# A hybrid decoder block on one core: gated units made by VectorE between convolution taps, and the attention output with tokens on partitions

## The chip, the core and the metric

The kernel runs on one core of one Trainium2 chip. The metric is the device time of one execution in microseconds. Five engines work at once, each on its own queue of instructions: TensorE (PE in the profile, its weight loads PEld), VectorE (DVE), ScalarE (ACT), GpSimd (POOL) and SyncE (SP), which issues nearly all transfers. They are ordered by semaphores that the kernel sets by hand. SBUF holds 128 partitions; PSUM has 8 banks of 128 x 512 f32.

## What is computed

One decoder block over 512 tokens and 16 meta tokens of width 1024, all in f32:

```python
hn = rmsnorm(h, norm1_g[i]);  proj = hn @ w_in[i]
q, k, v, og, dlow, glu, gates = split(proj)
log_a = log_sigmoid(dlow @ w_decay_up[i] + b_decay[i]) / 16
o = gla_chunked(q * 128**-0.5, k, v, log_a)               # 4 heads, dk 128, dv 256
o = o * rsqrt(mean(o * o, axis=-1) + EPS)                 # per token and head
branch_a = (o * gla_norm_g[i]) * silu(og)
u_val, u_gate = split(glu, 2);  u = u_val * sigmoid(u_gate)
u = causal depthwise conv of width 31 over u, + conv_b
branch_b = silu(layernorm(u, conv_ln_g[i], conv_ln_b[i])) @ w_pw2[i]
g_a, g_b = split(sigmoid(gates + b_gate[i]), 2)
h = h + (g_a * branch_a + g_b * branch_b) @ w_out[i]
h = h + hier_moe(rmsnorm(h, norm2_g[i]), ...)             # 64 experts of width 512, two per token
return rmsnorm(h, final_norm_g)[:, N_META:, :]
```

## The kernel before, in words

Activations stand with channels on partitions and tokens along the free axis (hnT, 8 blocks of 128 channels by 528 tokens). The weights of w_in, w_pw2 and w_out come in 18 chunks of 512 columns through a ring of three.

TensorE's order up to the experts is fixed by hand. First x is turned and the first norm applied. Then come the "pairs" (proj528, L554): a block of 128 output channels for all 528 tokens, in two PSUM banks, four pairs in turn (next_pair waits for pair_free). The pairs are eight value blocks and eight gate blocks of the gated units by turns, the low-rank step of the decay, a key block, four decay steps (L600) and three more key blocks. ScalarE takes them: for unit c it copies the value half into glu_t[c % 2] (L976) and puts tanh of half the gate into glu_t[2 + c % 2] (L979); GpSimd multiplies the two and adds the value (L1181 to L1183) into U, and counts u_ready. For the decay, ScalarE makes four steps (L999 to L1004) and GpSimd adds two of their results (L1187).

VectorE runs the convolution as 31 taps on each of 8 channel blocks, two blocks at a time (L1378 to L1389): one tensor_scalar, then 30 scalar_tensor_tensor a block, all on its own queue in that order. GpSimd sums the blocks (L1194).

Next TensorE makes queries and values in blocks of 512 columns, one bank each (proj512, L620, and L637). While it does, VectorE scans the decay (L1395) and centres the convolution by a mean that TensorE makes with a matmul (L644); ScalarE squares (L1036), GpSimd sums the squares (L1200), and a matmul makes the variance (L653).

Then 24 blocks follow (NSLOT), one proj512 each: eight gates of the attention, eight blocks of og, eight gates of the convolution. Behind each block TensorE runs the attention tasks of that slot. Per chunk c of 128 tokens they are: seven levels ("lv") and the diagonal ("diag") of the scores, each through PSUM bank 4 or 5; the output "o" (banks 6 and 7); "kd" and the update of the state "S"; and the norm of the output, in two steps. The output stands with value channels on partitions (16 matmuls at L707 and L708). VectorE copies it (L1488), GpSimd squares it (L1230), TensorE sums over partitions ("ss", L689), VectorE and GpSimd make the reciprocal root, VectorE spreads it on four diagonals (L1411), TensorE broadcasts it by a matmul with ones ("bc", L692), and VectorE multiplies o by it, by the norm weight, and the gates GT by the result (L1467 to L1473). The exponents that a level needs are made by VectorE (L1443), ScalarE (L1055) and GpSimd (L1219, L1220) from E, a ring of six. A list of tasks, dealt out to the slots from slot 3 on, sets the order on every engine: VectorE makes the differences of slot b and then takes the scores of slot b - 1; ScalarE and GpSimd go through the tasks of slot b before they empty the bank of block b.

Behind the 24 blocks come the convolution's projection (8 blocks, L620 from 516.59 us on), w_out (L749), the router, and 64 experts of three 2 MB weights each, streamed by SyncE through ten slots.

## Time and profile before

| | us |
|---|---|
| median of 3 runs | 1635.76 (1635.27 to 1637.58) |
| profiled execution | 1636.13 |
| its span | 1634.4 |
| TensorE busy | 1426.1 (87%) |
| VectorE busy | 510.5 (31%) |
| ScalarE busy | 178.5 (11%) |
| GpSimd busy | 310.8 (19%) |
| mean granted clock of TensorE | 0.984 |

The page of the profile gives busy times and groups of instructions over the whole span; the shares are averages over stages with different limits. In its rows a matmul in f32 is two records, so "x16" at L620 is one block of eight matmuls. Times count from the first instruction. "[2.32 <-ACTq L989]" behind a row is the idle time of the engine ahead of it and what ended it.

### The profile page before, as it was taken

To read this page: it belongs to the slowest core of one execution; us is meant where nothing else is said; L and a number is where in the kernel's file an instruction comes from. 1 tells how busy PE (TensorE), PEld (TensorE's weight loads), DVE (VectorE), ACT (ScalarE), POOL (GpSimd) and SP (SyncE) were. 2 spreads that over 40 slices of the span, in tenths; PEclk is the share of its full clock that TensorE was granted. 3 is DMA by queue.
4 is the path that set the end of the run, shared out by engine and by line. 5 is a ranking of instruction groups with operands and counts; after the bars stand their busy time and mean duration, and the time that the engine had idled before them with its cause. 6 is when DMAs were issued, how large, how long until landed. Compare 5 with 4: busy or idle time off the path is not lost.

```text
span 1634.4 us, 18487 instructions
## 1 busy us (share of the span) xinstructions
PE 1426.1 (87%) x7942; PEld 825.7 (51%) x7942; DVE 510.5 (31%) x906; ACT 178.5 (11%) x328; POOL 310.8 (19%) x260
## 2 busy tenths in 40 slices
PE   8999999999989999999987887887787787787786
PEld 7887544455555446655444444444444444444442
DVE  2789993545543215511111111111111111111114
ACT  3003212211110002000000000000000000000001
POOL 2587203433430000111110010010010010001000
PEclk9999999899999999999999999999999999999999
DMA  6214121111112644999999999999999999999974
GB/s 216 86 70 155 58 97 52 52 52 53 52 52 65 252 167 178 383 419 425 424 424 425 424 424 425 425 425 425 424 426 424 426 424 425 426 425 425 424 317 182
DMA packets 72449, 467.97 MB, mean 286 GB/s; under 512 B 15004, under 2 KB 23512, under 8 KB 48303
## 3 DMA queue, kind: packets, MB, share of 16 engines
q1 hardware_dynamic: 62351, 456.38, 68.0%
q0 software_dynamic: 10000, 10.40, 1.8%
q8 instruction: 63, 1.03, 0.3%
q14 instruction: 19, 0.16, 0.0%
q10 hardware_dynamic: 16, 0.00, 0.0%
HBM read 466.33 MB, written 24.64 MB: 300 GB/s over the span
## 4 chain that ended last, share of the span: by engine, by line
PE 46%; DMA 46%; POOL 3%; DVE 3%; issue 1%; ACT 0%; POOLq 0%; DVEq 0%; ACTq 0%
DMA arena<-w_ed 20%; PE PS L620 15%; DMA arena<-w_eg 15%; DMA arena<-w_eu 12%; PE PS L842 7%; PE PS L554 6%; PE PS L749 3%; PE PS L637 3%; PE PS L857 3%; POOL arena L1181 2%; PE PS L680 2%; PE PS L530 1%; PE PS L713 1%; PE PS L707 0%; PE PS L938 0%
## 5 line engine op out<-in xcount | busy, mean ns | idle before, releaser
L842 PE MATMUL PS<-arena 128*64 128x256 f32 x4096 | 499.6, 395 | 100.7 <-DMA arena<-w_eg 79.9
L842 PEld LDWEIGHTS PS<-arena 128*64 128x64 f32 x4096 | 305.2, 136 | 296.5 <-issue 133.5
L857 PE MATMUL PS<-arena 128*64 128x512 f32 x1024 | 233.2, 596 | 62.6 <-DMA arena<-w_ed 62.6
L620 PE MATMUL PS<-arena 128*128 128x512 f32 x576 | 256.4, 602 | 0.7 <-ACT arena L985 0.7
L1772 DVE COPY arena<-PS 128x256 f32<-128x256 f32 x64 | 27.1, 424 | 536.7 <-PE PS L851 536.5
L1258 POOL DMA_INDIRECT y_rows<-arena,to_rows x62 | 61.9, 999 | 679.1 <-ACT arena L1112 670.4
L620 PEld LDWEIGHTS PS<-arena 128*128 128x128 f32 x576 | 109.7, 193 | 133.3 <-issue 131.3
L857 PEld LDWEIGHTS PS<-arena 128*64 128x64 f32 x1024 | 79.3, 136 | 188.2 <-issue 185.1
L1384 DVE SCALAR_TENSOR_TENSOR arena<-arena 128x512 f32<-128x512 f32 x240 | 169.0, 779 | 0.0
L554 PE MATMUL PS<-arena 128*128 128x264 f32 x608 | 136.0, 386 | 1.2 <-ACTq L1001 1.2
L554 PEld LDWEIGHTS PS<-arena 128*128 128x128 f32 x608 | 115.3, 190 | 21.6 <-ACTq L1001 1.7
L1709 DVE SCALAR_TENSOR_TENSOR arena<-arena,PS 128x256 f32<-128x256 f32 x64 | 26.9, 421 | 242.5 <-ACT arena L1119 242.5
L1119 ACT ACTIVATE arena<-PS 128x256 f32<-128x256 f32 x64 | 24.5, 383 | 622.9 <-PE PS L842 622.9
L1181 POOL TENSOR_TENSOR arena<-arena 128x528 f32<-128x528 f32 x8 | 75.0, 9376 | 49.2 <-ACT arena L979 49.2
L1112 ACT ACTIVATE arena<-PS 128x512 f32<-128x512 f32 x64 | 38.2, 597 | 272.0 <-PE PS L857 265.7
L1250 POOL DMA_INDIRECT arena<-hn_rows,idx_pair x31 | 32.6, 1050 | 159.0 <-PE PS L833 135.2
L749 PE MATMUL PS<-arena 128*128 128x512 f32 x128 | 56.2, 594 | 1.7 <-DVEq L1524 1.7
L637 PE MATMUL PS<-arena 128*128 128x512 f32 x128 | 55.8, 594 | 0.0
L1172 POOL TENSOR_TENSOR arena<-arena 128x1 f32<-128x1 f32 (+2 forms) x18 | 12.3, 682 | 177.8 <-DVE arena L1530 135.4
L1776 DVE TENSOR_TENSOR arena<-PS,arena 128x1024 f32<-128x1024 f32 x31 | 38.0, 1224 | 14.3 <-PE PS L833 14.1
L637 PEld LDWEIGHTS PS<-arena 128*128 128x128 f32 x128 | 24.2, 190 | 31.3 <-issue 30.5
L1459 DVE COPY_PREDICATED arena<-masks,PS 128x512 f32<-128x512 uint8 x32 | 23.5, 733 | 50.8 <-PE PS L680 44.3
(231 smaller groups left out, 918.3 us busy)
## 6 DMA issues: line engine op xcount, KB each, us to landing
arena<-w_eg SPq DMA_DIRECT2D x64, 2048.0 KB, 47.5
arena<-w_eu SPq DMA_DIRECT2D x64, 2048.0 KB, 46.8
arena<-w_ed SPq DMA_DIRECT2D x64, 2048.0 KB, 47.0
arena<-w_in SPq DMA_DIRECT2D x10, 2048.0 KB, 7.8
arena<-w_in SPq DMA_DIRECT2D x8, 1024.0 KB, 9.4
y_rows<-arena SPq DMA_DIRECT2D x8, 512.0 KB, 11.8
arena<-w_pw SPq DMA_DIRECT2D x2, 2048.0 KB, 8.3
arena<-w_out SPq DMA_DIRECT2D x2, 2048.0 KB, 17.2
```

Of the source, the lines that this page charges most:

```text
L554: t = pe.matmul(PS[0:rows, b + hf, 0:HALF], w[:, k, cols], hnT[:, k, HALF * hf:HALF * hf + HALF], start=(k == 0), stop=(k == KT - 1))
L620: t = pe.matmul(PS[:, b, :], w[:, k, P * c:P * c + P], moving[:, k, 0:T], start=(k == 0), stop=(k == KT - 1))
L637: t = pe.matmul(PS[:, b, :], hnT[:, k, P * i:P * i + P], w[:, k, :], start=(k == 0), stop=(k == KT - 1))
L680: m = pe.matmul(PS[:, bank, P * h:P * h + P], ev[:, h, :], ev[:, h, :], start=True, stop=True)
L749: t = pe.matmul(PS[:, b, :], GT[:, k, P * i:P * i + P], w[:, k, :], start=(k == 0), stop=(k == KT - 1))
L842: t = pe.matmul(PS[CAP * g:CAP * g + CAP, bank, 256 * a:256 * a + 256], xv[:, k, col0:col0 + CAP], w[:, k, g], start=(k == 0), stop=(k == ...
L857: t = pe.matmul(PS[CAP * g:CAP * g + CAP, 6 + e, :], hT[e][:, j % 2, j // 2, :], w[:, j, 512 * g:512 * g + 512], start=(j == 0), stop=(j = ...
L1112: act.activation(ysb[e], PS[:, 6 + e, :], ACT.Copy).then_inc(sem(f"y_taken{e}"), 1)
L1181: link(pool.tensor_tensor(g, g, v, ALU.mult))
L1258: pool.indirect_dma_start(y_d, bass.IndirectOffsetOnAxis(ap=to_rows[:, n:n + 1], axis=0), ysb[e], None, bounds_check=4 * T - 1, oob_is_err ...
L1384: m = dve.scalar_tensor_tensor(out=cv[:, d, :], in0=U[:, d, t:t + T], scalar=cw(t, d), in1=cv[:, d, :], op0=ALU.mult, op1=ALU.add)
L1776: dve.tensor_tensor(xT[i % 2], PS[:, 0:2, :].rearrange("p a (k t) -> p (a k) t", k=4), norm2_pk.rearrange("p (k o) -> p k o", o=1).to_broa ...
```

## The change

- Gated units: ScalarE makes the tanh of the gate only, into one of four buffers. VectorE makes the unit with three scalar_tensor_tensor, (gate + 1) * value, where the value is read from PSUM: units 0 and 1 ahead of the convolution, units 2 to 7 at fixed places between taps (glu_at). A value pair is then freed by u_ready instead of pair_free. GpSimd's three instructions per unit are gone.
- Order of the pairs: the low-rank step ahead of the last unit, and the decay steps between the keys.
- Norm of the convolution: the mean is made one value block earlier, the variance two blocks later than the mean (it was behind the last value block), the broadcast in slot 0 instead of 2, and attention tasks begin in slot 2 instead of 3.
- Attention output: the operands of the output matmuls are exchanged, so that tokens stand on partitions (8 matmuls of 256 columns). VectorE copies it (o_raw). ScalarE squares each head with a sum along the free axis ("sq"), GpSimd adds EPS and takes the power, ScalarE copies with the reciprocal root as scale ("sc"). TensorE turns the result back in two tasks of four transposes ("tn"), and VectorE multiplies the gates GT by what stands in PSUM. The norm weight is folded into the product with og. Tasks "ss" and "bc", GpSimd's square and the four diagonals per chunk are gone.
- The tasks' order is new: the state update S of a chunk comes behind the first level of the next chunk, and sq, sc, tn stand between levels 1 to 3; the last chunk's are alone in slot 23. An output waits for its diagonal to be taken, an update for its kd, no longer for all scores so far.

```diff
-        tasks = [("kdm", 0), ("Sm", 0)]
+        tasks = [("kdm", 0)]
         for c in range(NT):
             body = [("lv", c, i) for i in range(7)] + [("diag", c)]
             if c:
-                body.insert(2, ("ss", c - 1))
-                body.insert(5, ("bc", c - 1))
-            if c < NT - 1:
-                body.append(("kd", c))
-            body.append(("o", c))
-            if c < NT - 1:
-                body.append(("S", c))
-            tasks += body
-        tasks += [("ss", NT - 1), ("bc", NT - 1)]
+                body[1:4] = [("sq", c - 1), ("lv", c, 1), ("sc", c - 1), ("lv", c, 2), ("tn", c - 1, 0), ("lv", c, 3), ("tn", c - 1, 1)]
+            body.insert(1, ("S", c - 1) if c else ("Sm", 0))
+            tasks += body + ([("kd", c)] if c < NT - 1 else []) + [("o", c)]
+        last_tasks = [("sq", NT - 1), ("sc", NT - 1), ("tn", NT - 1, 0), ("tn", NT - 1, 1)]
         e_tasks = [t for t in tasks if t[0] in ("kdm", "lv", "kd")]
-        s_tasks = [t for t in tasks if t[0] in ("kdm", "lv", "diag", "kd", "ss", "bc")]
+        SCORES = ("kdm", "lv", "diag", "kd", "tn")
+        s_tasks = [t for t in tasks + last_tasks if t[0] in SCORES]
         a_tasks = [t for t in tasks if t[0] in ("Sm", "o", "S")]
-        NSLOT = 24
+        NSLOT, FIRST_SLOT = 24, 2
         slots = [[] for _ in range(NSLOT)]
-        left = list(tasks)
-        for b in range(3, NSLOT):
-            n = 2 if b < 13 else -(-len(left) // (NSLOT - b))
-            for _ in range(min(n, len(left))):
-                slots[b].append(left.pop(0))
-        assert not left
+        on_pe = len([t for t in tasks if t[0] not in ("sq", "sc")])
+        n = 0
+        for t in tasks:
+            slots[FIRST_SLOT + n * (NSLOT - 1 - FIRST_SLOT) // on_pe].append(t)
+            n += t[0] not in ("sq", "sc")
+        slots[NSLOT - 1] = last_tasks
...
+        PAIRS = ["value", "gate"] * 7 + ["low", "value", "gate", "key", "decay", "decay", "key", "decay", "key", "decay", "key"]
+        pair_taken = []
+        for n, kind in enumerate(PAIRS):
+            values = PAIRS[:n + 1].count("value")
+            pair_taken.append(("u_ready", values) if kind == "value" else ("pair_free", n + 1 - values))
+        def pair_no(kind, n):
+            return [u for u, k in enumerate(PAIRS) if k == kind][n]
...
                 if u >= 4:
-                    pe.wait_ge(sem("pair_free"), u - 3)
+                    s, n = pair_taken[u - 4]
+                    pe.wait_ge(sem(s), n)
...
             for n in range(4):
                 w = chunk_ready(n)
                 for c in range(2):
+                    if n == 3 and c:
+                        decay_low()
                     if n or c:
                         proj528(w, slice(P * c, P * c + P))
                     if c:
                         pe.wait_ge(sem("prm_ready"), 2)
                     proj528(w, slice(256 + P * c, 256 + P * c + P))
...
             w = chunk_ready(C_K)
             proj528(w, slice(0, P))
             pe.wait_ge(sem("dlow_ready"), 1)
...
+            decay_up(0)
+            decay_up(1)
+            proj528(w, slice(P, 2 * P))
+            decay_up(2)
+            proj528(w, slice(2 * P, 3 * P))
+            decay_up(3)
+            proj528(w, slice(3 * P, 4 * P))
+            pe.wait_ge(sem(pair_taken[-1][0]), pair_taken[-1][1])
...
-                    if j and i == 1:
                         pe.wait_ge(sem("conv_summed"), 8)
                         pe.matmul(PS[:, 6, :], mean_w, conv_sum, start=True, stop=True).then_inc(sem("ln_mean"), 1)
+                    if j and i == 2:
+                        pe.wait_ge(sem("ln_sq_used"), 8)
+                        for a in range(NT):
+                            t = pe.matmul(PS[:, 7, a:a + 1], sq_sum[:, P * a:P * a + P], mean_w[:, 0:1], start=True, stop=True)
+                        t.then_inc(sem("ln_var"), 1)
...
+                elif kind == "tn":
+                    pe.wait_ge(sem("o_scaled"), c + 1)
+                    for h in range(H):
+                        m = pe.transpose(PS[:, bank, P * h:P * h + P], o_n[:, 512 * t[2] + P * h:512 * t[2] + P * h + P], ident)
...
-                pe.wait_ge(sem("score_taken"), n_s[0])
+                made_by = {"Sm": ("kdm", c), "S": ("kd", c), "o": ("diag", c)}[kind]
+                pe.wait_ge(sem("score_taken"), s_tasks.index(made_by) + 1)
                 if kind == "o":
                     pe.wait_ge(sem("qe_ready"), c + 1)
                     for h in range(H):
...
+                        o = PS[:, 6 + h // 2, DV * (h % 2):DV * (h % 2) + DV]
+                        pe.matmul(o, qe[c % 2][:, h, :], S[:, h, :], start=True, stop=False)
+                        m = pe.matmul(o, scT[c % 2][:, h, :], V[:, c, DV * h:DV * h + DV], start=False, stop=True)
...
             for c in range(8):
-                if c >= 2:
-                    act.wait_ge(sem("u_ready"), c - 1)
+                if c == 7:
+                    take_low()
+                u = pair_no("gate", c)
+                if c >= 4:
+                    act.wait_ge(sem("u_ready"), c - 3)
                 act.wait_ge(sem("pair_done"), u + 1)
-                act.activation(split(glu_t[c % 2]), pair_view(u), ACT.Copy).then_inc(sem("pair_free"), 1)
-                u += 1
-                act.wait_ge(sem("pair_done"), u + 1)
-                act.activation(split(glu_t[2 + c % 2]), pair_view(u), ACT.Tanh, scale=0.5).then_inc(sem("pair_free"), 1)
-                u += 1
+                act.activation(split(glu_t[c % 4]), pair_view(u), ACT.Tanh, scale=0.5).then_inc(sem("pair_free"), 1)
...
+                    if t[0] == "sq":
+                        c = t[1]
+                        act.wait_ge(sem("acc_taken"), a_tasks.index(("o", c)) + 1)
+                        if c:
+                            act.wait_ge(sem("score_done"), s_tasks.index(("tn", c - 1, 1)) + 1)
+                        for h in range(H):
+                            m = act.activation(o_n[:, DV * h:DV * h + DV], o_raw[:, DV * h:DV * h + DV], ACT.Square, scale=float(DV) ** -0.5,
+                                               accum_out=ss[:, h:h + 1])
+                        m.then_inc(sem("o_sq"), 1)
+                    if t[0] == "sc":
+                        c = t[1]
+                        act.wait_ge(sem("o_rstd"), c + 1)
+                        for h in range(H):
+                            m = act.activation(o_n[:, DV * h:DV * h + DV], o_raw[:, DV * h:DV * h + DV], ACT.Copy, scale=rs[:, h:h + 1])
+                        m.then_inc(sem("o_scaled"), 1)
...
-                    if t[0] == "o":
-                        pool.wait_ge(sem("acc_taken"), a_tasks.index(t) + 1)
-                        if c >= 1:
-                            pool.wait_ge(sem("score_done"), s_tasks.index(("ss", c - 1)) + 1)
-                        pool.tensor_tensor(o_sq, o_t, o_t, ALU.mult).then_inc(sem("o_sq"), 1)
-                    if t[0] == "ss":
-                        rsqrt(rs[:, 0:H], "score_taken", s_tasks.index(t) + 1, "o_rstd")
+                    if t[0] == "sq":
+                        pool.wait_ge(sem("o_sq"), c + 1)
+                        link(pool.tensor_scalar(rs[:, 0:H], ss[:, 0:H], EPS, None, ALU.add))
+                        pool.tensor_tensor(rs[:, 0:H], rs[:, 0:H], nhalf.to_broadcast([P, H]), ALU.pow).then_inc(sem("o_rstd"), 1)
...
+            def glu(c):
+                u = pair_no("gate", c)
+                dve.wait_ge(sem(pair_taken[u][0]), pair_taken[u][1])
+                g, b = glu_t[c % 4], 2 * (pair_no("value", c) % 4)
+                for at, a0, n, bank, from_ in ((30, 0, HALF, b, 0), (30 + HALF, HALF, T - HALF, b + 1, 0), (14, T, META, b + 1, T - HALF)):
+                    m = dve.scalar_tensor_tensor(out=U[:, c, at:at + n], in0=g[:, a0:a0 + n], scalar=1.0,
+                                                 in1=PS[:, bank, from_:from_ + n], op0=ALU.add, op1=ALU.mult)
+                m.then_inc(sem("u_ready"), 1)
+            glu_at = {(0, 11): 2, (0, 21): 3, (2, 1): 4, (2, 10): 5, (2, 20): 6, (4, 0): 7}
+            glu(0)
+            glu(1)
             n = 0
             for c in range(0, 8, 2):
                 dve.wait_ge(sem("u_ready"), c + 2)
                 for t in range(TAPS):
+                    if (c, t) in glu_at:
+                        glu(glu_at[c, t])
...
+                    elif kind == "tn":
+                        gt = GT[:, 4 * t[2]:4 * t[2] + 4, P * c:P * c + P]
+                        dve.wait_ge(sem("ga_ready"), 8)
+                        dve.tensor_tensor(gt, gt, bank, ALU.mult).then_inc(sem("score_taken"), 1)
                         dve.wait_ge(sem("score_taken"), s + 1)
-                        g = prm[:, PB + R_GLA:PB + R_GLA + 8].rearrange("p (k o) -> p k o", o=1).to_broadcast([P, 8, P])
-                        link(dve.tensor_tensor(o_t, o_t, g, ALU.mult))
-                        gt = GT[:, :, P * c:P * c + P]
-                        dve.wait_ge(sem("ga_ready"), 8)
-                        m = dve.tensor_tensor(gt, gt, o_t, ALU.mult)
-                        link(m)
-                        if c == NT - 1:
+                        if t == ("tn", NT - 1, 1):
...
-                    m = dve.tensor_copy(o_t.rearrange("p (a b) t -> p a (b t)", a=2), pair)
+                    if c:
+                        dve.wait_ge(sem("o_scaled"), c)
+                    m = dve.tensor_copy(o_raw.rearrange("p (a v) -> p a v", a=2), pair)
...
-                        link(dve.tensor_tensor(GT[:, k, :], GT[:, k, :], th[k % 2], ALU.mult))
+                        link(dve.scalar_tensor_tensor(out=GT[:, k, :], in0=GT[:, k, :], scalar=par(R_GLA, k), in1=th[k % 2], op0=ALU.mult, op1=ALU.mult))
```

## Rows read from the trace of the kernel before

**Rows 1.** Busy time by stage; us, busy (instructions) by engine, PEclk, DMA share, GB/s.
```profile
140.00:160.00 20.00, 16.44 (x65) 13.13 (x64) 17.27 (x21) 11.43 (x16) 12.07 (x11) 0.91 0.59 233
290.00:310.00 20.00, 17.11 (x36) 8.02 (x35) 9.62 (x18) 4.91 (x10) 7.44 (x8) 0.74 0.30 106
470.00:490.00 20.00, 16.31 (x68) 10.69 (x67) 5.43 (x8) 2.93 (x5) 8.59 (x11) 0.91 0.00 0
505.00:525.00 20.00, 17.77 (x47) 8.66 (x46) 4.84 (x6) 0.69 (x1) 2.90 (x2) 0.83 0.16 53
786.00:1634.00 848.00, 674.03 (x4640) 369.09 (x4636) 117.07 (x210) 58.12 (x117) 81.94 (x83) 0.99 0.97 408
```

**Rows 2.** Chain that ended last, among the experts: start us, us, what.
```profile
932.52 46.49 DMA arena<-w_ed
```

**Rows 3.** Timeline of GpSimd: start us, us, engine, line, operation, idle before.
```profile
63.06 30.62 POOL L1181 TENSOR_TENSOR arena<-arena 128x528 f32<-128x528 f32 x1 [11.41 <-ACT arena L979]
...
154.58 1.61 POOL L1187 TENSOR_TENSOR arena<-arena 128x528 f32<-128x528 f32 x1 [4.12 <-ACT arena L1004]
...
171.89 1.07 POOL L1194 COPY arena<-arena 128x512 f32<-128x512 f32 x1
...
195.16 3.12 POOL L1194 TENSOR_TENSOR arena<-arena 128x512 f32<-128x512 f32 x2 [17.19 <-DVE arena L1384]
...
249.50 9.73 POOL L1200 TENSOR_TENSOR arena<-arena 128x512 f32<-128x512 f32 x7
```

**Rows 4.** Timeline of TensorE through the pairs, to the queries.
```profile
26.52 107.02 PE L554 MATMUL PS<-arena 128*128 128x264 f32 x480
...
145.13 5.51 PE L600 MATMUL PS<-arena 128*128 128x264 f32 x16 [2.32 <-ACTq L989]
151.89 21.63 PE L554 MATMUL PS<-arena 128*128 128x264 f32 x96 [1.24 <-ACTq L1001]
174.21 27.73 PE L620 MATMUL PS<-arena 128*128 128x512 f32 x64 [0.70 <-ACT arena L985]
```

**Rows 5.** Timeline of VectorE: taps, scans, centring.
```profile
52.68 39.84 DVE L1384 SCALAR_TENSOR_TENSOR arena<-arena 128x512 f32<-128x512 f32 x60
...
146.26 49.48 DVE L1384 SCALAR_TENSOR_TENSOR arena<-arena 128x512 f32<-128x512 f32 x60
...
238.23 7.61 DVE L1395 TENSOR_TENSOR_SCAN arena<-arena 128x128 f32<-128x128 f32 x20
247.33 4.87 DVE L1400 TENSOR_TENSOR arena<-arena,PS 128x512 f32<-128x512 f32 x8 [1.49 <-PE PS L644]
```

**Rows 6.** Timeline of TensorE: the three largest gaps in attention.
```profile
295.50 0.96 PE L674 MATMUL PS<-arena 128*16 128x128 f32 x4 [2.12 <-POOL arena L1211]
...
476.94 3.45 PE L680 MATMUL PS<-arena 128*128 128x128 f32 x16 [3.26 <-POOL arena L1220]
...
514.75 2.04 PE L692 MATMUL PS<-arena 128*128 128x512 f32 x2 [2.23 <-DVE arena L1411]
```

**Rows 7.** Timeline of TensorE: one chunk's transposes, output, update, sums, broadcast.
```profile
344.94 0.60 PE L677 MATMUL PS<-arena 128*128 128x128 f32 x4
346.37 0.46 PE L707 MATMUL PS<-arena 128*128 128x128 f32 x2 [0.83 <-issue]
...
349.79 0.39 PE L708 MATMUL PS<-arena 128*128 128x128 f32 x2
...
356.89 1.89 PE L713 MATMUL PS<-arena 128*128 128x256 f32 x8
...
367.26 1.84 PE L689 MATMUL PS<-arena 128*128 128x1 f32 x16
...
384.57 1.02 PE L692 MATMUL PS<-arena 128*128 128x512 f32 x2
```

**Rows 8.** Groups of instructions by line and shape: busy us, mean ns, idle before.
```profile
L1709 DVE SCALAR_TENSOR_TENSOR arena<-arena,PS 128x256 f32<-128x256 f32 x64 | 26.9, 421 | 242.5 <-ACT arena L1119 242.5
...
L954 ACT ACTIVATE arena<-arena 128x1024 f32<-128x1024 f32 x4 | 4.2, 1056 | 2.2 <-DMA arena<-x 1.9
...
L954 ACT ACTIVATION_READ_ACCUMULATOR arena<-arena 128x1 f32 x4 | 0.7, 186 | 0.0
```

More of the change, by code:

```diff
@@ L649, in _ @@
                 t.then_inc(sem("single_done"), 1)
-            pe.wait_ge(sem("ln_sq_used"), 8)
-            for i in range(NT):
-                t = pe.matmul(PS[:, 7, i:i + 1], sq_sum[:, P * i:P * i + P], mean_w[:, 0:1], start=True, stop=True)
-            t.then_inc(sem("ln_var"), 1)
             n_e, n_s, n_a = [0], [0], [0]
@@ L1001, in _ @@
                 act.nop().then_inc(sem("pair_free"), 1)
-                u += 1
                 link(act.activation(glu_t[2 + h % 2], glu_t[2 + h % 2], ACT.Exp, scale=-1.0))
                 act.activation(glu_t[2 + h % 2], glu_t[2 + h % 2], ACT.Ln, bias=1.0).then_inc(sem("decay_logs"), 1)
-            for h in range(1, H):
-                keys(h)
+            keys(0)
+            act.wait_ge(sem("u_ready"), 8)
+            decay(0)
+            decay(1)
+            keys(1)
+            decay(2)
+            keys(2)
+            decay(3)
+            keys(3)
             s = 0
@@ L1024, in values @@
                         take_meta_values(0)
-                    if j and i == 1:
                         conv_squares()
```

99 lines of the change are left out of this document (37 added, 62 removed).

## Prediction

> **What bounds the kernel now.** I read the busy time by stage first, then the chain of work that ended last, then the timelines of single engines where the chain leaves TensorE. The stages show two parts [rows 1]. Up to 656 us TensorE is all but always busy: apart from the four stretches of 20 us shown, which hold its gaps, the time from 20 to 516 us has under 6 us without a matmul. From 786 us to the end it is busy 674 of 848 us while the DMA engines are at 0.97 and move 408 GB/s, and the chain there is one expert load after another [rows 2]. The experts' loads are released by the work ahead of them, and the change touches nothing from the projection of the convolution branch on (516.6 us), so that part moves as a whole: a microsecond of TensorE's time saved before it is a microsecond of the span. The question is what TensorE loses before 516.6 us, in three ways: gaps, stretches at half clock behind gaps, and matmuls that the change removes.
>
> The clock: the granted clock of the four stretches that hold gaps is 0.91, 0.74, 0.91 and 0.83 over 20 us each [rows 1]; all else from 20 to 470 us is at 1.00. The engine fell to its 1.2 GHz level behind a gap each time. Lost: (0.09 + 0.26 + 0.09 + 0.17) x 20 = 1.8 + 5.2 + 1.8 + 3.4 us.
>
> **Part 1, the gated units.** Now ScalarE copies the value half out of PSUM and makes a tanh of the gate half, and GpSimd multiplies and adds them (L1181 to L1183). GpSimd's multiply takes 1.3 us alone, but 30.6 us where it comes in the midst of VectorE's taps (L1384), and in the next pair of channels 36.1 us: both end 1.2 us after the taps of that pair do [rows 3, 5]. ScalarE waits for it with its two buffers, PSUM pairs come free late, and TensorE has gaps of 2.32 and 1.24 us and 5.51 us for the decay matmuls at L600 [rows 4]. VectorE waits too: the first pair's taps end at 92.5 us, the third's start only at 146.3 us, and one pair takes 40.7 us [rows 5].
> After: VectorE makes a unit by three scalar_tensor_tensor that take the value half from PSUM. None such is in the trace; the nearest is L1709, with PSUM in the same place, 421 ns for 256 columns [rows 8], so 264 + 248 + 16 columns cost at most 3 x 0.42 = 1.3 us and at least (264 + 248 + 16)/512 of a tap's 0.66 us, 0.7 us. I take 0.8 us: instructions issued back to back start earlier than the one before ends (a tap is recorded as 0.74 us and they start 0.66 us apart [rows 5]). ScalarE loses 8 copies, GpSimd 24 instructions.
> Does TensorE then wait for VectorE? A projected pair takes 107.02/15 = 7.13 us [rows 4], so gate c is ready at 26.5 + 7.13(2c + 1) us plus 0.6 us of tanh (and 2 us for the low-rank step ahead of the last). Units 0 and 1 are made by 49.8 us, taps start then, and the units placed between taps are reached at 64, 78, 93, 106, 120 and 136 us; their gates are ready at 63, 77, 91, 106, 120 and 136 us. VectorE may wait some tenths; TensorE needs the freed pairs 7 us or more later. So this stage has no gap left: 15 pairs, the low-rank step (2.0), one key (7.1), four decay steps (3.5), three keys (21.4) and the 0.70 us gap that stays bring the queries from 174.2 to about 168.4 us. I book the two gaps and the clock, 2.32 + 1.24 + 1.8 = **5.4 us**. ScalarE's decay steps (5.2 us each, two table loads among them) lie between the keys now and end at 167.8 us, behind TensorE by 0.1 us: no new wait.
>
> **Part 2, the convolution's norm, moved ahead.** TensorE asks for the mean after the first value block of the second half, for the variance two blocks later, and attention starts in block 2 instead of 3. The work is the same; only slack changes. The convolution: 49.8 us, four pairs of 40.7 us (0.92 + 39.8, [rows 5]), 6 units of 0.8 us, 7.7 us lost to GpSimd in the third pair (49.5 - 39.8 less 2 us for the old units), 2 us at the start of the fourth: it ends at 227 us, against 238.3 us. GpSimd's last two sums take 2.9 us more: 230.5 us. TensorE comes for them nine blocks of 6.9 us (27.73/4, [rows 4]) and 2.7 us of short steps after 168.4, at 233.2 us. Scans (7.61 us) end at 235 us, centring and squares need 11.9 us from its start to GpSimd's last sum (247.33 us to 249.50 + 9.73 us, [rows 3, 5]), 247 us; TensorE comes two blocks after the mean, at 247.9 us. Cover: 2.7 us and 0.9 us. Cost **nothing**, and a late microsecond costs a microsecond, plus up to 5 us of clock.
> At the start of attention the gap of 2.12 us at 295.5 us goes [rows 6]: VectorE's last norm step then ends at 273 us and TensorE comes for the first exponent at 280 us.
>
> **Part 3, the attention output.** Per chunk of 128 tokens TensorE loses the sums of squares (1.84 us) and the broadcast (1.02), and its 16 output matmuls of 128 columns (346.37 to 350.18 us, 3.81) become 8 of 256, costed as those of L713, 1.89 us for four: 3.78. It gains 8 transposes, 2 x 0.60 us as at L677. Together -1.69 us, four times: **-6.8 us** [rows 7]. VectorE loses, per chunk, the diagonals and three passes over 1024 columns, and gains two multiplies of 512; that is off the path.
> Gaps from 293 to 516 us: 2.12, 3.26 and 2.23 us [rows 6] and seven more of 0.42 to 1.31 us, together **13.9 us**; clock behind them 5.2 + 1.8 + 3.4 = **10.4 us** [rows 1]. They are waits for a wide copy, for GpSimd's power that stands ahead of the next level's multiply, and for chains within one block of TensorE. The change orders the steps so that each link has a projection (6.87 us) over it, and a matmul waits only for the score that it uses. New chain on ScalarE: four squares with sums (0.36 + 0.19 us each, from 1.06 and 0.19 us for 1024 columns), GpSimd's add and power (1 to 2 us), four scaled copies (0.36 us each, [rows 8]): with VectorE's copy 7.2 us. Queued behind the waits on ScalarE and GpSimd is the next level's exponent and multiply, for which TensorE comes a projection later; I walked the 22 blocks and found 2 to 3 us of cover. What stays: 0.85 us ahead of the last output, 0.5 us where an update follows an output, about 0.3 us in each of four blocks with three scores in two banks, 0.3 us in the last block, where the chain stands bare: **+2.9 us**. Square, tanh and exponent need no table load between them now, so none is added. SyncE's queue holds the residual, the router's weights, the first experts and the first half of w_out behind the end of attention; that end comes no later against TensorE's projections, so nothing waits there. VectorE's folded norm weight costs nothing (the same instruction with a scalar).
>
> **The sum.** -5.4 - 13.9 - 10.4 - 6.8 + 2.9 = -33.6 us. The profiled execution took 1636.1 us, 1634.4 of it span, 0.4 us above the median of the runs: 1636.1 - 33.6 = **1602.5 us**.
>
> **A rule that speaks against part 1.** The trace has GpSimd held for 30.6 us by some 45 taps, yet four adds (L1187) and the first sums in the third pair wait for one tap at most [rows 3]. The Trainium skill, page "SBUF — State Buffer", section "Who interferes with whom", says that a VectorE instruction with two SBUF inputs and a GpSimd instruction that reads SBUF exclude each other for a whole instruction, by issue order. By that rule no GpSimd add waits longer than a tap and my sum stands; by the 30.6 us row the decay adds could be held too, which is the next two rivals. The four adds in the trace agree with the rule, the two multiplies do not.
>
> **The rivals.**
> (a) The norm chain is late. Units at 1.3 us each, or GpSimd's contention as large again, make the convolution 3 to 5 us later than walked; less 0.9 to 2.7 us of cover, and 2 to 5 us of clock behind the new gap: +7 us, **1610 us**. For it: cover is thin. Against: it needs an error in one direction. 20%.
> (b) The gaps in attention only move: ScalarE's and GpSimd's new waits leave half of the 24.3 us: **1615 us**. For it: GpSimd's order of steps made the largest gap now. 13%.
> (c) A decay add is held until the third pair of channels ends (178 us instead of 148). ScalarE's third decay step waits for the first add, TensorE's last pairs for ScalarE: queries start at 178.6 + 5.2 + 0.6 + 5.2 + 0.6 = 190 us, +22 us and 2 us of clock: **1627 us**. For it: the 30.6 us row. Against: the same instruction was not held in the same pair. 8%.
> (d) Slower: the same add is held through the fourth pair as well, since VectorE has no idle moment between the two now (both rows that were held ended with VectorE idle). Taps end at 218 us, queries start at 231 us: +63 + 2 - 33.6: **1667 us**. It is slower than before once the add is held more than 33 us, beyond 181 us. Against: at 195.2 us GpSimd got in at such a border [rows 3]. 4%.
> (e) VectorE's units let more slack through than I booked and the 2.9 us do not appear: **1598 us**, 5%.
> My forecast, 1599 to 1608 us: 50%.
>
> **Numbers.** 1602.5 us is the likeliest. The range 1596 to 1622 us holds the forecast, (a), (b) and (e), 88% of the cases, less their tails; it leaves out (c) and (d). Faster by over 0.2% (3.3 us, about what a measurement here can tell from none): 0.94; slower 0.04; same 0.02.
>
> **What would show it.** Right: no GpSimd row above 2 us before 180 us; queries start near 168 us; taps of the four pairs without gaps of VectorE over 0.5 us; conv ends near 227 us; a granted clock of 1.00 from 20 to 500 us; the branch projection starts near 485 us. Wrong: a gap of TensorE at the mean or the variance (a), gaps at the output or behind the exponents (b), L1187 of over 10 us (c, d), or a unit of over 1.3 us. The forecast fails as a whole if the expert stage does not move with its start, which the loads' back-to-back chain excludes [rows 2].

## The result, and the profile after

The kernel after took 1626.87 us in the median (1626.59 to 1627.26), the one before 1635.59 us in the same rounds: ratio 0.9944 [0.9927, 0.9962]. That is 8.7 us less, where the prediction had 33.2 us; 1626.87 lies above its range and on its rival (c), 1627 us. The profiled execution took 1627.26 us with a span of 1625.1 us and a mean granted clock of 0.987. Slow executions (of the kernel before in the rounds of e5 to e11, 1660 to 1664 us, and one of e5, 1635.25 us) are left out of the ratios, but for one of 1659.77 us that widens the intervals of e10 and e11.

Busy time by stage, read as [rows 1]: engine times with instructions, then PEclk, DMA share and GB/s.

```profile
140.00:160.00 20.00, 20.00 (x92) 17.10 (x91) 20.00 (x31) 10.00 (x13) 12.58 (x1) 1.00 0.68 256
290.00:310.00 20.00, 20.00 (x59) 9.68 (x59) 13.32 (x25) 9.32 (x16) 9.86 (x11) 1.00 0.00 0
470.00:490.00 20.00, 19.60 (x73) 10.89 (x72) 6.80 (x10) 2.41 (x4) 5.81 (x8) 1.00 0.27 100
505.00:525.00 20.00, 20.00 (x54) 9.24 (x53) 4.14 (x6) 2.12 (x5) 1.15 (x1) 1.00 0.70 223
171.00:196.00 25.00, 5.61 (x7) 2.37 (x8) 25.00 (x29) 11.18 (x14) 16.24 (x8) 0.52 0.14 52
786.00:1625.00 839.00, 658.81 (x4560) 360.83 (x4556) 114.77 (x206) 57.15 (x115) 79.89 (x81) 0.99 0.97 407
```

The four stretches in which TensorE stood still before are full now and at a clock of 1.00. A new one is there: from 171 to 196 us TensorE is busy 5.6 us of 25, at its 1.2 GHz level. The expert stage is as before, 0.97 of the DMA engines at 407 GB/s.

TensorE's timeline, against [rows 4]: the gap stands ahead of the queries.

```profile
142.18 1.94 PE L598 MATMUL PS<-arena 128*128 128x264 f32 x8
...
159.98 7.29 PE L561 MATMUL PS<-arena 128*128 128x264 f32 x32
...
190.39 30.32 PE L637 MATMUL PS<-arena 128*128 128x512 f32 x64 [23.13 <-ACT arena L1001]
```

The profile names ScalarE's copy (L1001) as releaser. One view further back, the chain that ended last from 130 to 210 us (start, us, what) names whom ScalarE waited for:

```profile
146.70 0.66 ACT arena L1012
...
147.42 31.37 POOL arena L1209
...
189.84 0.51 ACT arena L1001
...
190.39 20.02 PE PS L637 x40
```

GpSimd's first decay add (L1209) stands for 31.37 us, where such an add takes 1.3 us when nothing hinders it. An instruction of GpSimd that is recorded so much longer is called held below: GpSimd has asked for it and cannot go on. One that takes its usual time, or at most the rest of one tap more, is called let in. GpSimd's timeline, against [rows 3], has it together with the second add:

```profile
147.42 32.79 POOL L1209 TENSOR_TENSOR arena<-arena 128x528 f32<-128x528 f32 x2 [134.48 <-ACT arena L1012]
184.24 1.39 POOL L1209 TENSOR_TENSOR arena<-arena 128x528 f32<-128x528 f32 x1 [4.03 <-ACT arena L1012]
```

VectorE's timeline says when it was let in, against [rows 5]:

```profile
136.05 0.91 DVE L1402 SCALAR_TENSOR_TENSOR arena<-arena,PS 128x264 f32<-128x264 f32 x3 [1.07 <-ACT arena L996]
...
137.79 39.83 DVE L1417 SCALAR_TENSOR_TENSOR arena<-arena 128x512 f32<-128x512 f32 x60
177.54 2.96 DVE L1420 TENSOR_SCALAR arena<-arena 128x512 f32<-128x512 f32 x2
180.42 47.32 DVE L1417 SCALAR_TENSOR_TENSOR arena<-arena 128x512 f32<-128x512 f32 x60
227.65 7.61 DVE L1428 TENSOR_TENSOR_SCAN arena<-arena 128x128 f32<-128x128 f32 x20
```

Sixty taps of the third pair run without a break, and the add ends at 178.79 us, 1.25 us after the first instruction that is no tap. ScalarE has two buffers for these steps; its third step waits for the first add:

```profile
152.74 0.59 ACT L1001 ACTIVATE arena<-PS 128x528 f32<-128x528 f32 x1
178.88 0.70 ACT L1008 ACTIVATE arena<-PS,arena 128x528 f32<-128x528 f32 x1 [25.54 <-POOL arena L1209]
```

Behind it the attention is what was hoped for. Of [rows 6] the three large gaps are gone; from the queries to the branch projection these four are left on TensorE:

```profile
373.69 1.16 PE L697 MATMUL PS<-arena 128*128 128x128 f32 x8 [0.39 <-DVE arena L1494]
...
403.34 2.00 PE L725 MATMUL PS<-arena 128*128 128x256 f32 x8 [0.43 <-DVE arena L1516]
...
478.01 1.16 PE L697 MATMUL PS<-arena 128*128 128x128 f32 x8 [0.40 <-DVE arena L1494]
...
496.51 0.67 PE L719 MATMUL PS<-arena 128*128 128x256 f32 x2 [0.93 <-issue]
...
507.78 55.10 PE L637 MATMUL PS<-arena 128*128 128x512 f32 x128
```

Where the time went: the queries start 16.2 us later (190.39 against 174.21). From there to the branch projection TensorE takes 317.4 us instead of 342.4, and that projection 55.10 instead of 57.23 us, as it no longer begins at 1.2 GHz: -27.1 us. Together -10.9 us (w_out starts at 564.56 instead of 575.50); the span is 9.3 us shorter, so 1.6 us of the gain were lost again in the stages behind; where was not traced.

### The profile page after: what moved, and what is told of

The parts are those of the page before. It is cut to its first block, busy times and chain, and to the rows that moved or that the text cites. A ratio compares the mean times of both kernels' runs of the same rounds, so it can differ in the third digit from the quotient of the medians.

```text
span 1625.1 us, 18308 instructions
## 1 busy us (share of the span) xinstructions
PE 1403.3 (86%) x7838; PEld 810.8 (50%) x7838; DVE 490.1 (30%) x918; ACT 187.2 (12%) x368; POOL 239.0 (15%) x236
## 4 chain that ended last, share of the span: by engine, by line
DMA 47%; PE 47%; POOL 2%; DVE 1%; ACT 1%; issue 1%; POOLq 0%; SPq 0%; DVEq 0%; ACTq 0%
DMA arena<-w_ed 20%; PE PS L637 15%; DMA arena<-w_eg 15%; DMA arena<-w_eu 12%; PE PS L854 7%; PE PS L561 7%; PE PS L761 3%; PE PS L654 3%; PE PS L869 3%; POOL arena L1209 2%; PE PS L697 2%; DMA hn_rows<-arena 1%; PE PS L536 1%; PE PS L950 0%; PE PS L954 0%
## 5 line engine op out<-in xcount | busy, mean ns | idle before, releaser
L854 PE MATMUL PS<-arena 128*64 128x256 f32 x4096 | 494.6, 392 | 103.9 <-DMA arena<-w_eg 78.0
L637 PEld LDWEIGHTS PS<-arena 128*128 128x128 f32 x576 | 108.9, 192 | 152.6 <-issue 128.9
L561 PEld LDWEIGHTS PS<-arena 128*128 128x128 f32 x608 | 115.6, 190 | 19.9 <-issue 0.4
L1209 POOL TENSOR_TENSOR arena<-arena 128x528 f32<-128x528 f32 x4 | 35.6, 8898 | 142.8 <-ACT arena L1012 142.8
L654 PEld LDWEIGHTS PS<-arena 128*128 128x128 f32 x128 | 24.2, 190 | 30.5 <-issue 30.5
L761 PEld LDWEIGHTS PS<-arena 128*128 128x128 f32 x128 | 23.9, 190 | 30.2 <-issue 27.7
```

Source lines behind the costliest of these rows:

```text
L561: t = pe.matmul(PS[0:rows, b + hf, 0:HALF], w[:, k, cols], hnT[:, k, HALF * hf:HALF * hf + HALF], start=(k == 0), stop=(k == KT - 1))
L637: t = pe.matmul(PS[:, b, :], w[:, k, P * c:P * c + P], moving[:, k, 0:T], start=(k == 0), stop=(k == KT - 1))
L654: t = pe.matmul(PS[:, b, :], hnT[:, k, P * i:P * i + P], w[:, k, :], start=(k == 0), stop=(k == KT - 1))
L761: t = pe.matmul(PS[:, b, :], GT[:, k, P * i:P * i + P], w[:, k, :], start=(k == 0), stop=(k == KT - 1))
L854: t = pe.matmul(PS[CAP * g:CAP * g + CAP, bank, 256 * a:256 * a + 256], xv[:, k, col0:col0 + CAP], w[:, k, g], start=(k == 0), stop=(k == ...
L1209: pool.tensor_tensor(Bf[:, h, :], glu_t[h % 2], glu_t[2 + h % 2], ALU.add).then_inc(sem("decay_taken"), 1)
```

## The experiments

Two theories at first. **Hold:** the add is held by the unbroken row of taps, and everything else of the change is worth what was forecast; without the hold the time is about 1602 us. **Rival:** part 1 is dear in itself (ScalarE's decay steps between the keys, pairs freed late), and TensorE would wait there without the hold too. The expectations of e1 and e2 name one more, M: with the queries earlier, TensorE would wait for the mean and the variance instead.

**e1: the four decay adds by VectorE, between taps.**

```diff
-                pool.tensor_tensor(Bf[:, h, :], glu_t[h % 2], glu_t[2 + h % 2], ALU.add).then_inc(sem("decay_taken"), 1)
+            add_at = {(4, 8): 0, (4, 12): 1, (4, 17): 2, (4, 22): 3}
+                        dve.tensor_tensor(Bf[:, h, :], glu_t[h % 2], glu_t[2 + h % 2], ALU.add).then_inc(sem("decay_taken"), 1)
```

> The four decay additions are made by VectorE between taps of the third pair of channels (taps 8, 12, 17, 22) and no longer by GpSimd. Theory H (the loss is GpSimd's first decay addition, held 31.4 us by the taps, and ScalarE's wait for it): TensorE's gap of 23.1 us at 190 us goes, the queries start near 168.5 us, the gap's half-clock stretch goes with it (2.5 us of work at half clock), VectorE has 4 x 0.7 us more in its chain, which the cover of the mean should still hold: 1626.9 - 22 - 2.5 = 1602 us, at most 1606 if 2 us of VectorE's addition show. Rival M (the gap only hides a second limit: with the queries 22 us earlier, TensorE comes to the mean and the variance before VectorE and GpSimd are done): a new gap of 5 to 10 us near 235 to 250 us and 1608 to 1616 us.

Measured: 1600.88 us, 0.9784 [0.9768, 0.9801] of before. Timelines of VectorE and TensorE:

```profile
149.48 0.69 DVE L1414 TENSOR_TENSOR arena<-arena 128x528 f32<-128x528 f32 x1
...
235.32 4.87 DVE L1434 TENSOR_TENSOR arena<-arena,PS 128x512 f32<-128x512 f32 x8 [2.71 <-PE PS L660]
```
```profile
169.08 27.73 PE L637 MATMUL PS<-arena 128*128 128x512 f32 x64 [0.70 <-ACT arena L1001]
...
483.89 55.10 PE L637 MATMUL PS<-arena 128*128 128x512 f32 x128
```

An add costs VectorE 0.69 us. The queries start at 169.08 us, ahead of them stands the same 0.70 us as before the change, and the branch projection starts at 483.89 us. By the medians 26.0 us separate this kernel from the one after, by the two traced executions 24.2 us (1603.10 us, the slowest of the four, against 1627.26). The traces account for 23.9 us: 21.3 us of later queries and 2.6 us of half clock (30.32 against 27.73 us for the same 64 records). The rival falls. M falls too: VectorE waits 2.71 us for TensorE's mean, and TensorE has no gap at mean or variance.

**e2: the adds stay with GpSimd, ScalarE gets eight buffers instead of four,** and so waits for no add (its wait for decay_taken is gone; the buffers lie in memory that the gates use later).

> ScalarE gets separate buffers for all four decay steps and no longer waits for GpSimd; GpSimd still adds. Theory H: the first addition is still held for some 30 us, until the third pair's taps end near 178 us, but nobody waits for it: queries near 168.5 us, the additions and the sums of the convolution pile up behind 178 us and still end before the taps do; 1602 to 1605 us. If the holding itself needs ScalarE's wait (the addition and ScalarE block each other in some other way), the addition takes under 3 us here. Rival M as before: 1608 to 1616 us.

Measured: 1600.18 us, 0.9779 [0.9762, 0.9795]. GpSimd:

```profile
148.34 35.96 POOL L1208 TENSOR_TENSOR arena<-arena 128x528 f32<-128x528 f32 x4 [135.32 <-ACT arena L1011]
```

The first add is held as long as ever (31.36 us of these 35.96) and costs nothing, as the queries start at 168.88 us: the hold hurts only through ScalarE's wait for a buffer.

**e3: one pause of VectorE.** It waits behind the 14th tap of the third pair until the first add is done.

```diff
+                    if (c, t) == (4, 8):
+                        dve.wait_ge(sem("decay_taken"), 1)
```

> VectorE waits once, ahead of tap 8 of the third pair, until GpSimd has made its first decay addition; nothing else is changed. Theory H with an unbroken row of taps as the cause: the first addition takes 1.3 to 2.3 us instead of 31.4, VectorE pauses 1.3 to 2 us. What the other three do is open: if any addition that meets an unbroken row of taps is held, the second is held until the pair ends and ScalarE's fourth decay step waits for it, so the queries start near 185 us and the time is near 1621 us; if only the first contact of a pair is held (after one has got in, the later ones do too, as in the third pair of the kernel before), all pass in under 2.5 us, the queries start near 168.5 us and the time is 1602 to 1606 us.

Measured: 1601.73 us, 0.9791 [0.9775, 0.9807]. GpSimd:

```profile
148.04 1.30 POOL L1209 TENSOR_TENSOR arena<-arena 128x528 f32<-128x528 f32 x1 [135.10 <-ACT arena L1012]
153.54 1.74 POOL L1209 TENSOR_TENSOR arena<-arena 128x528 f32<-128x528 f32 x1 [4.19 <-ACT arena L1012]
159.21 1.75 POOL L1209 TENSOR_TENSOR arena<-arena 128x528 f32<-128x528 f32 x1 [3.94 <-ACT arena L1012]
166.17 17.03 POOL L1209 TENSOR_TENSOR arena<-arena 128x528 f32<-128x528 f32 x1 [5.21 <-DVE arena L1419]
```

The queries start at 168.58 us. VectorE's timeline has the pause:

```profile
149.38 32.66 DVE L1419 SCALAR_TENSOR_TENSOR arena<-arena 128x512 f32<-128x512 f32 x46 [1.61 <-POOL arena L1209]
```

A pause of 1.61 us of VectorE buys 25 us. The second and third adds are let in within one tap; the fourth is held for 17.03 us, and nobody waits for it.

**e4: the kernel before with part 1 alone.** **e5: the kernel after with part 1 taken back** (units by ScalarE and GpSimd, old order of the pairs; parts 2 and 3 stay).

> The kernel before with only the first part of the change: units by VectorE between taps and the new order of the pairs; norm of the convolution, slots and attention output as before. Theory H: the first part as made costs time, since its addition is held as in the changed kernel: queries near 190.4 us instead of 174.2, 2.5 us of half clock behind the gap, nothing saved later: 1635.6 + 16 + 2.5 = 1654 us. Rival: the first part saves its 5 us anyway and it is the attention part that gave less than expected: about 1630 us.

> The changed kernel with the first part taken back: units by ScalarE and GpSimd and the order of the pairs as before; the earlier norm of the convolution and the new attention output stay. Theory H: queries at 174.2 us as before; the convolution ends at 238.3 us, so TensorE now waits for the mean and for the variance, about 2 us each, with 2 to 5 us of clock; the attention part saves its 27 us: 1635.6 - 27 + 4 + 4 = 1616 us. If the attention part did not carry the gain, the time would stay above 1630 us. If the earlier norm needs no earlier convolution, it is 1608 us.

Measured: e4 1654.88 us, 1.0118 [1.0102, 1.0135]; e5 1613.37 us, 0.985 [0.9824, 0.9875]. TensorE in e4, then in e5:

```profile
191.47 29.21 PE L641 MATMUL PS<-arena 128*128 128x512 f32 x64 [23.13 <-ACT arena L1010]
```
```profile
174.19 27.73 PE L616 MATMUL PS<-arena 128*128 128x512 f32 x64 [0.70 <-ACT arena L976]
...
241.14 1.12 PE L639 MATMUL PS<-arena 128*128 128x512 f32 x2 [1.87 <-POOL arena L1199]
...
257.81 1.05 PE L643 MATMUL PS<-arena 128*128 128x1 f32 x8 [1.81 <-POOL arena L1205]
```

Part 1 alone makes the kernel 19.3 us slower, by the same 23.13 us gap. Without it parts 2 and 3 are worth 22 to 25 us. Beside e1 part 1 is worth 11 to 12.5 us once the hold is gone (by the ratios and by the medians); the traces show 9.1 us of it, by which the branch projection of e5 starts after that of e1: 5.1 us of earlier queries, and 3.7 us because the old units leave the convolution so late that the earlier norm of part 2 waits twice. The traced executions are 8.7 us apart, and the times of e5 lie between 1610.57 and 1614.96 us, so the rest may be scatter. The half clock that its expectation booked behind the two waits did not come.

**e10: e1 with part 2 taken back** (mean, variance, broadcast and first slot where they were before). **e11: e1 with every output and update waiting for all scores so far,** as before the change.

> The kernel with the decay additions on VectorE, and the second part of the change taken back: mean one block later, variance behind the last value block, broadcast in block 2, attention from block 3. By the prediction's account the gap of 2.12 us at the start of attention and its 5.2 us of clock belong to this part: 1600.9 + 8 = 1609 us, with a gap of about 2 us near 290 us and a half-clock stretch behind it. Rival: with the convolution's end 11 us earlier the old order would do as well, no gap, 1601 us.

> The kernel with the decay additions on VectorE, but each output and each state update waits for all scores so far, as in the kernel before. If the narrower wait carries part of the gain: about 0.8 us in front of each of three outputs and 0.9 us in front of each of three updates, no clock behind such short gaps, 1600.9 + 5 = 1606 us. If the gain comes from the order of the tasks alone: 1601 us.

Measured: e10 1610.79 us, 0.9797 [0.9696, 0.9898]; e11 1607.99 us, 0.9784 [0.9683, 0.9885]. The intervals are wide, so the traces carry the verdict; by the medians the two are 9.9 and 7.1 us slower than e1. TensorE in e10, then in e11:

```profile
289.81 0.60 PE L691 MATMUL PS<-arena 128*16 128x128 f32 x4 [2.13 <-POOL arena L1230]
...
492.99 55.10 PE L637 MATMUL PS<-arena 128*128 128x512 f32 x128
```
```profile
384.73 1.97 PE L724 MATMUL PS<-arena 128*128 128x256 f32 x8 [1.28 <-DVE arena L1494]
...
490.19 55.10 PE L637 MATMUL PS<-arena 128*128 128x512 f32 x128
```

In e10 the gap of [rows 6] at the first exponent is back, 2.13 us, and another of 1.71 us behind it, and TensorE runs at 1.2 GHz for 10.2 us: 3.8 + 5.1 = 8.9 us, of the 9.1 us by which the branch projection is later than in e1. In e11 eight gaps add up to 6.4 us, in e1 four to 2.1 us, and 3.4 us at half clock cost 1.7: 6.0 us of the 6.3 us. The expectation of e11 had no clock behind such short gaps; the clock fell at 285.9 us, behind one of 0.82 us.

**What holds an add, and what lets it in.** e6 and e7 put one 60 ns memset of one column on VectorE into the row: e6 3 us ahead of the first add's request, e7 (at tap (4, 10)) 2.3 us behind it.

```diff
+                    if (c, t) == (4, 6):
+                        dve.memset(spare, 0.0)
```

> The changed kernel with one memset of a single column by VectorE ahead of tap 6 of the third pair, some 3 us before GpSimd asks for its first addition. In the traces so far a request that met a row of 7, 14 or 15 taps started back to back was held until the row ended, one that met at most 6 was let in behind one tap. Theory L (the length of the unbroken row behind VectorE decides): the request meets about 4 taps, takes under 2 us, and so do those that matter after it; queries near 168.5 us, 1600 to 1603 us. Theory F (only a foreign instruction after the request lets it in): nothing changes, the addition takes 30 us, 1627 us.

> The same memset, but ahead of tap 10, about 3 us after the request. Theory F: the addition ends 3 to 4 us after it was asked for, the rest passes, 1600 to 1604 us. Theory L in its strict form (a held request is let in only where the row ends): a memset of 60 ns is an end of the row or it is not; if it is not, the addition takes 30 us, 1627 us.

Measured: e6 1601.01 us, 0.9781 [0.9762, 0.98]; e7 1602.65 us, 0.9785 [0.9765, 0.9804]. GpSimd in e6, then in e7:

```profile
147.79 1.57 POOL L1211 TENSOR_TENSOR arena<-arena 128x528 f32<-128x528 f32 x1 [134.85 <-ACT arena L1014]
...
165.93 16.41 POOL L1211 TENSOR_TENSOR arena<-arena 128x528 f32<-128x528 f32 x1 [5.18 <-DVE arena L1421]
```
```profile
147.90 3.53 POOL L1211 TENSOR_TENSOR arena<-arena 128x528 f32<-128x528 f32 x1 [134.96 <-ACT arena L1014]
```

In e7 the add is held until the memset at 150.22 us and gets in with it, as others did with a tensor_scalar or a unit. These and e1 to e3 fit one picture, a row that must be long to hold (let in behind up to 6 taps, held behind 7 or more). Three more kernels, all e1 with idle adds, copies or memsets of GpSimd among the taps of the first two pairs, tested that. Taps ahead of a request are counted as finished ones, from the last instruction that was no tap, the last pause of VectorE or the last tap that GpSimd had lengthened.

> The kernel with the additions on VectorE, and four extra operations of GpSimd on scratch columns, each asked for after 12 to 16 unbroken taps: a copy of 528 columns (one input), a memset of 528, an addition of 528 with two inputs, an addition of 16 columns. Whatever reads SBUF should be held until the next unit or pair (2 to 6 us here, since VectorE makes a unit soon), the memset should take its own 0.5 us or so. If the number of inputs decides, the copy passes. If it is the size, the addition of 16 columns passes. The time stays within 2 us of 1601 us.

> The kernel with the decay additions on VectorE, and four extra additions of 528 columns by GpSimd on scratch data, asked for when 6, 7, 5 and 8 taps have been made since the last unit (in this order, in the first two pairs). Theory L with the border seen so far: those at 6 and 5 are let in behind one tap and take under 2 us; those at 7 and 8 are held until the next unit or the pair's end, 4 to 9 us. If there is no such border (the outcome hangs on the fine timing of the request), the four come out in another pattern, for instance all four let in. Time within 3 us of 1601 us; each one let in costs VectorE about 1 us.

> The kernel of e1 with six more adds by GpSimd (128x528, operands in U, results that nobody reads) among the taps of the first two pairs: 3 taps behind a unit from PSUM; 8 tap counts after that one (a row of about 6 that began behind an add let in); 3 behind the next unit; 7 counts after that (a row of about 5 behind an add let in); 4 behind a unit in the second pair; and 5 behind the next. In the run before this one adds met rows of 5, 6, 6 and 7 taps that had begun behind a unit and all were held, while decay adds that met rows of 4 to 6 that had begun behind an add let in were not. Theory 1, what began the row matters (an add let in lengthens what the next may meet): requests 1 to 4 wait under 2 us each, 5 under 2 us, 6 is held to the next unit. Theory 2, it is the operands or their place: 1, 3 and 5 wait under 2 us and 2 and 4, which read what those of the run before read, are held until the next unit, some 5 to 9 us. Both: the time stays within 2 us of e1, 1601 to 1603 us, since nobody waits for these adds.

Measured, one run each: e8 1601.97, e9 1601.57, e12 1603.4 us; nobody waits for these instructions. GpSimd in e8, e9 and e12:

```profile
72.61 5.72 POOL L1210 COPY arena<-arena 128x528 f32<-128x528 f32 x1 [59.66 <-DVE arena L1429]
87.93 0.54 POOL L1212 MEMSET arena<- 128x528 f32 x1 [9.60 <-DVE arena L1429]
...
131.50 3.97 POOL L1216 TENSOR_TENSOR arena<-arena 128x16 f32<-128x16 f32 x1 [10.69 <-DVE arena L1429]
```
```profile
83.06 9.52 POOL L1211 TENSOR_TENSOR arena<-arena 128x528 f32<-128x528 f32 x1 [4.60 <-DVE arena L1424]
110.11 10.84 POOL L1211 TENSOR_TENSOR arena<-arena 128x528 f32<-128x528 f32 x1 [17.54 <-DVE arena L1424]
```
```profile
66.82 13.69 POOL L1211 TENSOR_TENSOR arena<-arena 128x528 f32<-128x528 f32 x2 [53.89 <-DVE arena L1424]
...
87.30 1.56 POOL L1211 TENSOR_TENSOR arena<-arena 128x528 f32<-128x528 f32 x1 [3.94 <-DVE arena L1424]
```

e8, with one request of each kind: what counts is that GpSimd reads SBUF. A copy with one input and an add of 16 columns are held, a memset, which only writes, is not. e9 refuted the border at 6 or 7 taps: all four requests, behind 5, 6, 6 and 7 taps, were held until the row ended. e12 refuted both of its theories as they were put: the first request, behind 3 taps only, was held for 12.16 us, while the operands were the same as those of adds let in. Over all traces the number that sorts most requests is in the brackets, GpSimd's idle time ahead of it:

| GpSimd idle ahead of the request | requests | taps ahead in the row | outcome |
|---|---|---|---|
| 1.3 to 4.3 us | 21 (before, after, e3 to e7, e12) | 1 to 6 | all let in, in 1.3 to 1.8 us |
| 4.6 us and more | 20 (before, after, e2 to e9, e12) | 3 to 16 | all held, 14 to the next instruction that is no tap, 6 to a pause of VectorE |
| 134.85 us | 1 (e6) | 3, behind VectorE's memset | let in, 1.57 us |
| 109.2 to 109.7 us | 3 (e1, e10, e11) | 1, behind a unit | let in, 0.61 us |

The last row is the copy with which GpSimd begins to sum the convolution, here in e1:

```profile
122.70 0.61 POOL L1212 COPY arena<-arena 128x512 f32<-128x512 f32 x1 [109.74 <-ACTq L987]
```

Left out are requests that met the last tap ahead of another instruction of VectorE, which waited for that tap only, and those right behind GpSimd's own work (under 1 us), which never waited longer. Between 4.30 us (the adds at 189.9 and 191.0 us of the kernels after and e4) and 4.60 us (e9) no request fell. So neither number sorts alone. Behind one tap a request got in even after 109 us of idleness, behind 5 it was let in after 4.3 us and held after 17.54 us (e9), and the request of e6 got in behind 3 taps where that of e12 was held. The table sorts what was seen; whether the time since GpSimd's last work is itself the cause stays open, and the row of e6 says that an instruction of VectorE can do the same. No run varied that time with all else equal.

## Why the prediction was wrong, point by point

**The step that failed** is in part 1: "ScalarE's decay steps (5.2 us each ...) lie between the keys now and end at 167.8 us ...: no new wait". It took the adds that release those steps as free. The time forecast for the queries was 168.4 us; they came at 190.39 (22 us late) and 2.6 us of half clock followed: 24.6 us, against a miss of 24.4 us. With the hold, or ScalarE's wait for it, taken out in any of four ways (e1, e2, e3, e6) the kernel takes 1600.2 to 1601.7 us, where the forecast was 1602.5.

**The reading that misled.** The kernel before has two multiplies held for 30.6 and 36.1 us and four adds let in, of which [rows 3] shows one each, and the prediction weighed "the same instruction was not held in the same pair" against rival (c) and gave it 8%. The line that told them apart stood in the brackets: the four adds follow GpSimd's own work by 3.58 to 4.12 us (154.58 us: 4.12), the multiplies come after 11.41 and 4.76 us of idleness. The second multiply in GpSimd's timeline of the kernel before:

```profile
105.78 36.08 POOL L1181 TENSOR_TENSOR arena<-arena 128x528 f32<-128x528 f32 x1 [4.76 <-ACT arena L979]
```

Between 4.12 and 4.76 us lies little, and no reader could have taken a rule from it; that the rows differ in it could be read. The change takes away the work that stood ahead of the adds: GpSimd has nothing to do for 134 us, and then the first add meets VectorE's row behind 14 taps. So the removal of 24 instructions, which looked like a pure gain, also removed what stood ahead of every add that had been let in; that this is why it was held is argued from the table and not shown. The next adds that met the row, 4.03 and 4.30 us behind the one before, are let in again.

**The rule.** The Trainium skill, page "SBUF — State Buffer", section "Who interferes with whom", lets a VectorE instruction with two SBUF inputs and a GpSimd instruction that reads SBUF exclude each other for a whole instruction, and does not count a GpSimd instruction that only writes. Who excludes whom agrees: units, which take one input from PSUM, open the row, and GpSimd's memset passes (0.54 us) where its copy is held (5.72 us). The length does not: by the rule an add waits for one tap of 0.74 us, and here it waited for some 46 of them, 31.36 us. The prediction hung its sum on that length although the 30.6 us row spoke against it; the row was the better witness.

**Rival (c) by its own steps.** Held to the end of the third pair (178 us; measured 178.8), queries at 190 us (190.39), 2 us of clock (2.6), 1627 us (1626.87). Rival (d) did not come: the add got in at the border of the pairs, as the row at 195.2 us said.

**Part 1, the rest.** Three unit instructions take 0.83 us and delay the next tap by 0.74 (0.8 was booked). The two gaps and the half clock ahead of the queries went: queries at 169.08 us in e1, -5.1 against the -5.4 booked (and the -5.8 between its 174.2 and 168.4 us, which is not the same sum). Within the pairs the taps run on, but VectorE waits 1.07 us for the last tanh, at 136.05 us, where "some tenths" and no gap over 0.5 us were forecast. The convolution ended at 227.65 us (227 forecast), in part by luck: the 7.7 us booked for GpSimd's additions in the third pair did not fall there (39.83 us for 60 taps, nothing lost) but in the fourth, behind the hold (47.32 us).

**Part 2.** GpSimd's last sum was put at 230.5 us, while 227 + 2.9 is 229.9; the cover at the mean was 0.6 us better than written. "Cost nothing" held: no gap of TensorE at mean or variance in e1, where the convolution ends at 225.01 us, nor in the kernel after, where the hold gives it 20 us more. The cover is real but thin: in e5, with the convolution as late as before, both waits appear, 1.87 and 1.81 us. What this part gains was booked under gaps and clock, 2.12 + 5.2 us; e10 measures 9.1.

**Part 3.** From queries to branch projection, without the hold's half clock, 342.4 became 314.8 us in e1, and the branch projection gave 2.1 us more (57.23 against 55.10 us): -29.7 us, against -13.9 - 10.4 - 6.8 + 2.9 = -28.2. The gaps that stay are 0.39, 0.42, 0.39 and 0.93 us, 2.1 of the 2.9 booked. Rival (b) is excluded by that; waiting only for the score that is used is worth 6.3 us of it (e11).

**The stage behind** moved with its start, less 1.6 us in the kernel after. In e1 w_out starts 34.8 us earlier than before; the medians are 34.7 us apart or, against the kernel before in the same rounds, 35.8 us, and the spans of the traced executions 33.4 us.

## What to carry to other kernels

Where two engines keep each other out, ask of every row in which they do not what stood ahead of it, and whether the change leaves that in place; two held rows out of six are a rule with an unknown condition, not noise. Work that is off the critical path can still be what releases it: before a long unbroken row of two-input VectorE instructions, let no step that TensorE needs wait for a GpSimd instruction that reads SBUF. Here more buffers for the engine between them, four adds of 0.7 us on VectorE itself, a pause of 1.61 us or one 60 ns instruction that breaks the row each brought 24 to 27 us. The lowest median is that of e2, 1600.2 us, 2.2% under the kernel before; the ratios of e1, e3, e6 and e7 lie within its interval.

## What the runs showed of the hardware that was not expected

- A GpSimd instruction that reads SBUF was kept out for 31.36 us by taps issued 0.66 us apart, and got in with the first instruction that was no tap (a tensor_scalar). Others got in with a unit that takes one input from PSUM, with a 60 ns memset, or at a pause of VectorE.
- Away from the last tap of a row, such an instruction was let in within a single tap in 21 of 21 cases in which GpSimd's last work had ended 1.3 to 4.30 us earlier. From 4.60 us on it was held in 20 of 24. Of the other four, three came behind one tap only and one behind three taps and a memset; a row of 3 taps was enough to hold one after 53.89 us of idleness.
- An add that is let in makes the tap beside it longer, 1.8 instead of 0.74 us; one that is held costs VectorE nothing, since 60 taps took 39.83 us with it, and 39.83 us in the fourth pair of e1, where GpSimd asked for nothing before the last tap.
